# Attention scores as three products of rounded parts instead of one fp32 product

## The chip, the cores and the metric

One core of a Trainium2 chip. The metric is the device time of one execution of the whole kernel in microseconds.

## The reference

One encoder layer over 1536 tokens of 1024 features (a prompt of 512 and a sample of 1024), all in fp32:

```python
h = rms_norm(x, norm_mix_g); z = h @ w_in
u, v, q, k, va, gate_a, gate_b = split(z)
ya = spatial_gating_mixer(u, v, ...) @ w_proj_a
yb = window_attention(q, k, va, q_norm_g, k_norm_g, sink) @ w_proj_b
merged = sigmoid(gate_a) * ya + sigmoid(gate_b) * yb
x = x + merged @ w_out
x = x + hierarchical_moe(rms_norm(x, norm_ffn_g), ...)
```

In `window_attention` there are 8 query heads and 2 key heads of 128 features. q and k are normed and rotated. Each block of 128 queries sees the block of keys before it, its own and the one after it (|distance| <= 128), and each head has a sink logit in the softmax's sum:

```python
s = einsum('bqgrd,bkgd->bgrqk', qi, ki) * scale
s = where(valid, s, -1e30)
p = softmax(concatenate([s, sink_l], axis=-1))[..., :-1]
o = einsum('bgrqk,bkgd->bqgrd', p, vi)
```

## The kernel before

The mixers run for three groups of 512 tokens (`g` = 0, 1, 2; group 0 is the prompt, 1 and 2 are the halves of the sample), then the experts. Within a group TensorE goes through 18 panels of weights (`PANELS`; `p`), each with up to four tiles (`j`) of 24 products: k, v, two of q, two of gate b, two of the projection b, and so on. A large product is made of three: a number is split into a rounded part `hi` (fp32r) and the rest `lo`, and hi x hi, hi x lo and lo x hi are added up in PSUM. ScalarE writes `hi` (a copy to fp32r), VectorE subtracts it from the source and writes `lo`. For the weights this is done quarter by quarter of a panel (L728 and L984), one panel ahead.

Every engine has its order written out by hand as a loop over `(g, p, j)`, with semaphores between them. What concerns the attention:

- In the q panels (`PQ`, `PQ + 1`) TensorE turns the rotated k tiles (`kT_tile`) and then the first four of eight q tiles (`qT_tile`, `i` = 0 to 3) from token-major to feature-major, into the banks `aux[2]` and `aux[3]` by turns. ScalarE copies each from PSUM into `kT` and `qT`.
- In the gate panels (`PGB`, `PGB + 1`, eight tiles of 24 products, L532 to L534) the attention is woven in, in 32 units `s` (head `s // 4`, block `s % 4`), four or five a tile. TensorE's `attend(g, s)` makes the scores of unit s (L566, into `aux[s % 2]`), the transposes of the weights of unit s-3 (L573), and the products with v of unit s-5 (L585). A unit has 384 columns of scores, or 256 where a block has no neighbour on one side in the sequence.
- The q tiles `i` = 4 to 7 are turned inside gate tiles 0 to 2. `Q_STEPS = {0: {2: 4}, 1: {4: 5, 6: 6}, 2: {2: 7}}` says at which of the eight steps k of TensorE's tile. They go into the main bank that the next tile will use, `main[(tile + 1) % 2]`: i = 4 and 7 into `main[1]`, 5 and 6 both into `main[0]`.
- `gate_steps(p, j)` gives the order that ScalarE and VectorE follow in a gate tile. Tile 0: quarter, unit 0, i = 4, unit 1, unit 2, quarter, units 3 and 4. Tile 1: units 5 and 6, quarter, i = 5, unit 7, i = 6, units 8 and 9. Tile 2: unit 10, i = 7, unit 11, quarter, units 12 to 14. After its tile ScalarE takes the tanh of the gate (L948), which frees the main bank.
- For a unit VectorE adds the mask and takes the maximum (L1248, which frees the scores' bank), makes the bias (L1251), and copies the turned weights of unit s-3 (L1259); ScalarE takes the exponential (L819, L821); GpSimd makes the reciprocal of the sum and scales the weights (L1465 to L1469). After a head's fourth block ScalarE and VectorE split the output (L828, L1265).

In the kernel before only ScalarE has work with a turned q tile (`copy_qT`); VectorE passes over that step.

Of the kernel before, what the change touches and what calls it, by code (L numbers as in the profile page):

```python
# [23 lines left out]
P = 128  # L24
# [149 lines left out]
def mixers(nc, a, held):  # L174
# [7 lines left out]
    raw = [place(f"raw{i}", [P, 1024], F32, at["raw"] + 4096 * i) for i in range(NRAW)]  # L182
    kT = place("kT", [P, 6, NKV, P], F32, at["kT"])
    va = place("va", [P, 6, NKV * HD], F32, at["va"])
# [3 lines left out]
    rA, B, C, Dd, T1, T2 = (at[name] for name in ("A", "B", "C", "D", "T1", "T2"))  # L188
    qT = place("qT", [P, NH, G], F32, rA)
    oT_hi = place("oT_hi", [P, NH, G], F32R, rA)  # L190
# [67 lines left out]
    def sem(name):  # L258
# [17 lines left out]
        sem("rsk_ready"), sem("k_summed"), sem("k_roped"), sem("q_roped"), sem("rsq_ready"))  # L276
    kT_ps, kT_done, va_done, qT_ps, qT_done, halo_kept = (
        sem("kT_ps"), sem("kT_done"), sem("va_done"), sem("qT_ps"), sem("qT_done"), sem("halo_kept"))
    s_ps, s_masked, negm_ready, exp_done, rden_ready, p_ready, nsink_ready = (
# [32 lines left out]
    const_in = held["const_in"]  # L312
    pool_step, den_ready = sem("pool_step"), sem("den_ready")

    def quarter(i):
# [119 lines left out]
    def tensor(pe):  # L435
# [103 lines left out]
        def kT_tile(g, t):  # L539
            pe.wait_ge(k_roped, kv_at(g, t))  # L540
            bank = take(2 + t % 2, (kT_done, kv_at(g, t)))
            for h in range(NKV):
                mm = pe.transpose(bank[:, h * P:(h + 1) * P], kn[:, t, h * P:(h + 1) * P], ident)
            mm.then_inc(kT_ps, 1)

        def qT_tile(g, i):
            pe.wait_ge(q_roped, 8 * g + i + 1)
            bank = take_bank(q_bank(i), (qT_done, 8 * g + i + 1))
            for h in range(4):
                mm = pe.transpose(bank[:, h * P:(h + 1) * P], qn[:, i // GT, i % GT, h * P:(h + 1) * P], ident)  # L550
            mm.then_inc(qT_ps, 1)

        def attend(g, s):

            if s < NU:
                h, n = divmod(s, GT)
                ch = chunks(g, n)
                if s == 0:
                    pe.wait_ge(kT_done, KV_BASE[g] + len(KV_TILES[g]))
# [155 lines left out]
    def scalar(act):  # L715
# [114 lines left out]
        def copy_kT(g, t):  # L830
            act.wait_ge(kT_ps, kv_at(g, t))
            if g == 2:
                act.wait_ge(halo_kept, 1)
            if t == KV_TILES[g][0]:
                act.wait_ge(h2_out, 16 * GT * g)
            act.activation(kT[:, t + 1, :, :],
                           aux[2 + t % 2][:, 0:2 * P].rearrange("p (h q) -> p h q", h=2), ACT.Copy).then_inc(kT_done, 1)

        def copy_qT(g, i):
            act.wait_ge(qT_ps, 8 * g + i + 1)  # L840
            q, t = i // GT, i % GT
            act.activation(qT[:, 4 * q:4 * q + 4, t * P:(t + 1) * P],
                           q_bank(i)[:].rearrange("p (h q) -> p h q", h=4), ACT.Copy).then_inc(qT_done, 1)

# [132 lines left out]
    def vector(dve):  # L977
# [211 lines left out]
        def rotate_k(g, t, bank):  # L1189

            if g == 2 and t == KV_TILES[g][0]:
                dve.wait_ge(rope_k_ready, 1)
# [5 lines left out]
            st, cr = rotate(g, head_at(g, None, t), bank, NKV, rope_k[:, t, :, :])  # L1198
            dve.tensor_tensor(st, st, cr, ALU.add).then_inc(k_summed, 1)
# [19 lines left out]
        def rotate_q(g, q, j):  # L1219
# [10 lines left out]
            st, cr = rotate(g, head_at(g, q, j), main[j], 4, rope_q[:, j, :, :])  # L1230
            dve.tensor_tensor(qn[:, q, j, :].rearrange("p (h d) -> p h d", h=4), st, cr, ALU.add).then_inc(q_roped, 1)

        def attend(g, s):
# [54 lines left out]
        for g in range(NG):  # L1288
            for p, j in [(p, j) for p in range(POUT) for j in range(4)] + [w for w in work_of(g) if w[0] >= POUT]:
# [6 lines left out]
                if True:  # L1296
# [46 lines left out]
                    if g == 1 and p == PK:  # L1343
                        if j == 0:
                            norm_x(1, HALO)
                        if j == 3:
                            halo_lo()
                    if p in (PGB, PGB + 1):
                        for what, n in gate_steps(p, j):
                            if what == "unit":  # L1350
                                attend(g, n)
                            elif what == "split":
                                split_lo((g * NP + p + 1) * NQ + n)
                    if g and p == PPB and j == 1:
                        gate_tiles(g - 1)
# [61 lines left out]
    def gpsimd(pool):  # L1417
# [24 lines left out]

        def tables(at, n, which):
# [3 lines left out]
            pool.dma_start(rope[:, 0:n, :, :], a["rope"][:, at:at + n, :, :]).then_inc(landed, 16)  # L1447
            if True:
# [4 lines left out]
        def gain_tables(at, n, which):  # L1453
            rope, gain, landed, ready = {"k": (rope_k, gain_k, rope_k_in, rope_k_ready),
                                         "q": (rope_q, gain_q, rope_q_in, rope_q_ready)}[which]
            pool.wait_ge(landed, 128)
            pool.tensor_tensor(rope[:, 0:n, :, :], rope[:, 0:n, :, :],
                               gain.unsqueeze(1).to_broadcast([P, n, 2, HD]), ALU.mult).then_inc(ready, 1)
# [41 lines left out]
        for g in range(NG):  # L1500
# [12 lines left out]
            for s in range(NU):  # L1513
                weigh(g, s)
            if g == 1:
                tables(4, 4, "k")
                tables(4, 4, "q")

            if g == 1:
                pool.wait_ge(o_ps, NU * g + NU)  # L1520
                pool.tensor_copy(kT[:, 0:2, :, :], kT[:, GT:GT + 2, :, :])
                pool.tensor_copy(va[:, 0:2, :], va[:, GT:GT + 2, :]).then_inc(halo_kept, 1)
                gain_tables(4, 4, "k")
                gain_tables(4, 4, "q")

            if g < 2:
                if g == 0:
                    pool.wait_ge(rope_set, 6)
                else:
                    pool.wait_ge(rope_q_ready, 1)  # L1530
                    pool.wait_ge(rope_k_ready, 1)
                pool.dma_start(bsp, a["b_spatial"].to_broadcast([P, NH * P]).rearrange("p (g q) -> p g q", g=NH)).then_inc(bsp_in, 16)
# [858 lines left out]
```

## Time and profile before

| | |
|---|---|
| median of 3 runs | 2113.71 us (2113.36 to 2115.78) |
| the profiled execution | 2113.9 us, span 2112.1 us |
| granted TensorE clock | 0.997 of full |
| TensorE busy | 2086.8 us, 99% |
| VectorE / ScalarE / GpSimd busy | 61% / 51% / 22% |
| scores (L566), 96 units | 192 matmul records |

The profile is of one execution. The rows give the start, the length and the engine of an instruction. A matmul's length is its latency, and matmuls overlap; what one costs in the queue is the distance to the next start.

### The profile page before, as it was taken

Reading aid. Unit: us, or ns where it says so; the run is one execution under the profiler, and the core shown is the slowest. Engines: PE = TensorE matmul, PEld = TensorE weight load, DVE = VectorE, ACT = ScalarE, POOL = GpSimd, SP = SyncE. Lnnn points to the kernel's source line nnn. Section 1 sums busy time; section 2 is a strip of 40 time slices with the busy share of each in tenths; the row PEclk is TensorE's granted clock in tenths of the full one; section 3 lists DMA queues with packets and bytes.
Section 4 is the critical chain, followed back from the end, with each engine's and each line's share of the span. In section 5 each row is a group of like instructions: output and inputs, shape, how many; then the busy total and the mean of one; then the engine's idle time right before and its main releaser. Section 6 shows DMA issues by size and latency. Waiting matters only on the chain.

```text
span 2112.1 us, 30313 instructions
## 1 busy us (share of the span) xinstructions
PE 2086.8 (99%) x10284; PEld 1733.2 (82%) x10284; DVE 1278.4 (61%) x1651; ACT 1072.8 (51%) x1584; POOL 467.8 (22%) x653
## 2 busy tenths in 40 slices
PE   8999999999999999999999999999999999999997
PEld 7788888888788888897888888757888888888886
DVE  5664233465554233565553424369999999998995
ACT  4553333344542432345533332138888888887884
POOL 4251011210451011203510012002222222122321
PEclk9999999999999999999999999999999999999999
DMA  7312322443113322552123224487998689999892
GB/s 226 101 41 90 97 84 92 137 181 99 62 52 114 100 90 80 174 170 75 41 80 95 86 80 168 176 347 276 362 383 319 235 313 335 384 376 370 289 343 64
DMA packets 108658, 379.46 MB, mean 180 GB/s; under 512 B 13506, under 2 KB 19827, under 8 KB 82964
## 3 DMA queue, kind: packets, MB, share of 16 engines
q1 hardware_dynamic: 91812, 335.64, 43.9%
q0 software_dynamic: 16752, 42.56, 7.5%
q8 instruction: 59, 0.97, 0.2%
q14 instruction: 35, 0.29, 0.0%
HBM read 402.78 MB, written 34.60 MB: 207 GB/s over the span
## 4 chain that ended last, share of the span: by engine, by line
PE 50%; DMA 4%; DVE 1%; ACT 1%; issue 1%; POOL 0%; POOLq 0%; SPq 0%; ACTq 0%; DVEq 0%
PE main L532 3%; PE main L534 3%; PE main L533 3%; DMA held_wu<-w_up_e 3%; PE main L2008 3%; PE main L2010 3%; PE main L2009 3%; PE main L1996 3%; PE aux L1994 3%; PE main L1994 3%; PE main L1995 3%; PE aux L1996 3%; PE aux L1995 3%; PE main L520 2%; PE main L522 2%; PE main L521 2%
## 5 line engine op out<-in xcount | busy, mean ns | idle before, releaser
L984 DVE TENSOR_TENSOR w_lo<-raw,w_hi 128x1024 fp32r<-128x1024 f32 (+1 forms) x216 | 250.4, 1180 | 316.7 <-ACT w_hi L728 316.6
L728 ACT ACTIVATE w_hi<-raw 128x1024 fp32r<-128x1024 f32 (+1 forms) x216 | 211.5, 1005 | 143.4 <-PE main L534 73.9
L532 PE MATMUL main<-e_g_hi,w_hi 128*128 128x512 f32 x576 | 237.4, 412 | 0.0
L534 PE MATMUL main<-e_g_hi,w_lo 128*128 128x512 f32 x576 | 225.7, 392 | 0.0
L533 PE MATMUL main<-e_g_lo,w_hi 128*128 128x512 f32 x576 | 225.0, 391 | 0.0
L2137 DVE TENSOR_TENSOR e_d_lo<-held_wd,e_d_hi 128x2048 fp32r<-128x2048 f32 x76 | 173.8, 2289 | 52.1 <-ACT e_d_hi L2066 51.9
L520 PE MATMUL main<-w_hi,e_g_hi 128*128 128x512 f32 (+1 forms) x560 | 203.7, 364 | 1.2 <-DVE e_g_lo L998 0.6
L522 PE MATMUL main<-w_hi,e_g_lo 128*128 128x512 f32 (+1 forms) x560 | 200.1, 357 | 0.0
L521 PE MATMUL main<-w_lo,e_g_hi 128*128 128x512 f32 (+1 forms) x560 | 199.9, 357 | 0.0
L2137 DVE TENSOR_TENSOR e_u_lo<-held_wu,e_u_hi 128x2048 fp32r<-128x2048 f32 x76 | 173.4, 2284 | 14.0 <-ACT e_u_hi L2066 14.0
L2137 DVE TENSOR_TENSOR e_g_lo<-held_wg,e_g_hi 128x2048 fp32r<-128x2048 f32 x76 | 173.6, 2284 | 3.7 <-ACT e_g_hi L2066 3.7
L2066 ACT ACTIVATE e_u_hi<-held_wu 128x2048 fp32r<-128x2048 f32 x76 | 145.7, 1920 | 31.2 <-PE main L1996 15.9
L2066 ACT ACTIVATE e_d_hi<-held_wd 128x2048 fp32r<-128x2048 f32 x76 | 145.8, 1918 | 21.4 <-PE main L2010 11.5
L2066 ACT ACTIVATE e_g_hi<-held_wg 128x2048 fp32r<-128x2048 f32 x76 | 145.9, 1919 | 14.8 <-DMA held_wg<-w_gate_e 13.8
L534 PEld LDWEIGHTS main<-e_g_hi,w_lo 128*128 128x128 f32 x576 | 108.4, 188 | 23.3
L533 PEld LDWEIGHTS main<-e_g_lo,w_hi 128*128 128x128 f32 x576 | 109.1, 189 | 19.1
L532 PEld LDWEIGHTS main<-e_g_hi,w_hi 128*128 128x128 f32 x576 | 109.0, 189 | 18.8
L1994 PE MATMUL aux<-e_g_hi,e_xT_hi 128*128 128x512 f32 x304 | 122.2, 402 | 0.6 <-DVE e_xT_lo L2142 0.5
L2008 PE MATMUL main<-e_d_hi,e_hidT_hi 128*128 128x512 f32 x304 | 121.6, 400 | 0.7 <-DVE e_hidT_lo L2157 0.7
L819 ACT ACTIVATE pr<-sm,stat,rsq 128x384 f32<-128x384 f32 (+1 forms) x96 | 64.5, 671 | 111.7 <-DVE stat L1251 105.7
L520 PEld LDWEIGHTS main<-w_hi,e_g_hi 128*128 128x128 f32 x560 | 106.5, 190 | 16.2 <-DVE e_g_lo L998 1.0
L522 PEld LDWEIGHTS main<-w_hi,e_g_lo 128*128 128x128 f32 x560 | 106.4, 190 | 15.2
(360 smaller groups left out, 4704.4 us busy)
## 6 DMA issues: line engine op xcount, KB each, us to landing
held_wg<-w_gate_e SPq DMA_DIRECT2D x78, 1024.0 KB
held_wu<-w_up_e SPq DMA_DIRECT2D x78, 1024.0 KB
held_wd<-w_down_e SPq DMA_DIRECT2D x76, 1024.0 KB
raw<-w_in SPq DMA_DIRECT2D x120, 512.0 KB, 3.6
raw<-w_proj_b SPq DMA_DIRECT2D x24, 512.0 KB, 3.6
raw<-w_proj_a SPq DMA_DIRECT2D x24, 512.0 KB, 3.7
raw<-w_out SPq DMA_DIRECT2D x24, 512.0 KB, 4.1
raw<-w_in SPq DMA_DIRECT2D x24, 256.0 KB, 4.5
```

Source lines behind the costliest of these rows:

```text
L520: pe.matmul(bank[:, 0:n], stat_hi(k), hi[:, k, 0:n], start=(k == 0), stop=False)
L521: pe.matmul(bank[:, 0:n], stat_hi(k), lo[:, k, 0:n], start=False, stop=False)
L522: mm = pe.matmul(bank[:, 0:n], stat_lo(k), hi[:, k, 0:n], start=False, stop=(k == KT - 1))
L532: pe.matmul(bank[:], hi[:, k, :], mov_hi[:, k, :], start=(k == 0), stop=False)
L533: pe.matmul(bank[:], hi[:, k, :], mov_lo[:, k, :], start=False, stop=False)
L534: mm = pe.matmul(bank[:], lo[:, k, :], mov_hi[:, k, :], start=False, stop=(k == KT - 1))
L728: act.activation(hi, buf, ACT.Copy).then_inc(w_hi_done, 1)
L984: dve.tensor_tensor(lo, buf, hi.bitcast(F32), ALU.subtract).then_inc(w_split, 1)
L1994: pe.matmul(ps[:], xT_hi[:, k, :], hi[w][:, k, :], start=(k == 0), stop=False)
L2008: pe.matmul(ps_y[h][:], hidT_hi[:, k, :], hi["d"][:, k, c], start=(k == 0), stop=False)
L2066: act.activation(half(hi[w], h), half(raw[w], h), ACT.Copy).then_inc(hi_done[w], 1)
L2137: dve.tensor_tensor(half(lo[w], h), half(raw[w], h), half(hi[w], h).bitcast(F32), ALU.subtract).then_inc(lo_done[w], 1)
```

## The change

The scores become three products of rounded parts: q_hi x k_hi, q_hi x k_lo and q_lo x k_hi. ScalarE's copies of the turned tiles round to fp32r (`kT_hi`, `qT_hi`). VectorE gets a subtraction after each (`lo_k`, `lo_q`), which waits for ScalarE's copy of the same tile and writes `kT_lo` or `qT_lo`. TensorE's banks of turned tiles, and its first scores, wait for VectorE's `turned_lo` where they waited for ScalarE's copy. In a gate tile `lo_q` stands in the place that `gate_steps` has for the tile. `qT_lo` lies where `tb` grows later. `kT_lo` lies where the rope table of k lies, so GpSimd loads that table and multiplies it by the gains again after the units of groups 0 and 1.

```diff
+    qT_hi, qT_lo = place("qT_hi", [P, NH, G], F32R, rA), place("qT_lo", [P, NH, G], F32R, C)
+    kT_lo = place("kT_lo", [P, 5, NKV, P], F32R, arena.at)
     rope_k = place("rope_k", [P, 5, 2, HD])
...
         def kT_tile(g, t):
             pe.wait_ge(k_roped, kv_at(g, t))
-            bank = take(2 + t % 2, (kT_done, kv_at(g, t)))
+            bank = take(2 + t % 2, (turned_lo, head_at(g, None, t)))
...
         def qT_tile(g, i):
             pe.wait_ge(q_roped, 8 * g + i + 1)
-            bank = take_bank(q_bank(i), (qT_done, 8 * g + i + 1))
+            bank = take_bank(q_bank(i), (turned_lo, head_at(g, i // GT, i % GT)))
...
                 if s % 16 == 0:
-                    pe.wait_ge(qT_done, 8 * g + s // 4 + 4)
+                    pe.wait_ge(turned_lo, head_at(g, s // 16, 3))
                 bank = take(s % 2, (s_masked, NU * g + s + 1))
-                pe.matmul(bank[:, 0:len(ch) * P].rearrange("p (c q) -> p c q", c=len(ch)), qT[:, h, n * P:(n + 1) * P],
-                          kT[:, n + ch[0]:n + ch[-1] + 1, h // REP, :], start=True, stop=True).then_inc(s_ps, 1)
...
+                pe.matmul(scores, q_hi, k_hi, start=True, stop=False)
+                pe.matmul(scores, q_hi, k_lo, start=False, stop=False)
+                pe.matmul(scores, q_lo, k_hi, start=False, stop=True).then_inc(s_ps, 1)
...
+        def lo_k(g, t):
+            dve.wait_ge(turned_hi, head_at(g, None, t))
+            dve.tensor_tensor(kT_lo[:, lo_slot(g, t + 1), :, :], aux[2 + t % 2][:, 0:2 * P].rearrange("p (h q) -> p h q", h=2),
+                              kT_hi[:, t + 1, :, :].bitcast(F32), ALU.subtract).then_inc(turned_lo, 1)
+
+        def lo_q(g, i):
+            q, t = i // GT, i % GT
...
+            if i == GT:
+                dve.wait_ge(q_roped, 8 * g + 8)
+            dve.wait_ge(turned_hi, head_at(g, q, t))
+            to = (slice(None), slice(4 * q, 4 * q + 4), slice(t * P, (t + 1) * P))
+            dve.tensor_tensor(qT_lo[to], q_bank(i)[:].rearrange("p (h q) -> p h q", h=4), qT_hi[to].bitcast(F32),
+                              ALU.subtract).then_inc(turned_lo, 1)
...
+                    if p == PQ:
+                        if j in KV_TILES[g]:
+                            lo_k(g, j)
+                        if j == 3 and g == 1:
+                            lo_k(g, HALO)
+                    if p == PQ + 1:
+                        lo_q(g, j)
                     if p in (PGB, PGB + 1):
                         for what, n in gate_steps(p, j):
                             if what == "unit":
                                 attend(g, n)
                             elif what == "split":
                                 split_lo((g * NP + p + 1) * NQ + n)
+                            else:
+                                lo_q(g, n)
...
+            if g == 0:
+                tables(0, 5, "k", gains=False)
+                gain_tables(5, "k", 5)
             if g == 1:
-                tables(4, 4, "k")
+                then(pool.tensor_copy(kT_lo[:, 0:2, :, :], kT_lo[:, GT - 1:GT + 1, :, :]))
+                tables(GT + 1, GT - 1, "k", first=2)
```

## Rows read from the trace of the kernel before

**Rows 1.** The page: busy time of the engines, share of the span, instructions.

```profile
PE 2086.8 (99%) x10284; PEld 1733.2 (82%) x10284; DVE 1278.4 (61%) x1651; ACT 1072.8 (51%) x1584; POOL 467.8 (22%) x653
```

**Rows 2.** Busy time by stage: window, its length, busy us of each engine (instructions), clock.

```profile
91.90:136.50 44.60, 44.29 (x244) 35.35 (x243) 26.79 (x78) 26.20 (x76) 27.96 (x54) 1.00 0.16 48
...
1206.00:1212.00 6.00, 6.00 (x22) 4.82 (x22) 0.89 (x3) 0.63 (x1) 0.13 (x1) 0.78 0.17 67
```

**Rows 3.** Timeline of TensorE in gate tiles 0 to 2 of group 0: start, length.

```profile
101.98 0.91 PE L566 MATMUL aux<-kT,qT 128*128 128x384 f32 x2
...
104.94 0.81 PE L566 MATMUL aux<-kT,qT 128*128 128x384 f32 x2
105.59 0.38 PE L573 MATMUL main<-ident,pr 128*128 128x128 f32 x2
...
107.60 0.59 PE L566 MATMUL aux<-kT,qT 128*128 128x256 f32 x2
108.03 0.38 PE L573 MATMUL aux<-ident,pr 128*128 128x128 f32 x2
...
109.61 0.60 PE L550 MATMUL main<-ident,qn 128*128 128x128 f32 x4
...
116.99 0.60 PE L550 MATMUL main<-ident,qn 128*128 128x128 f32 x4
```

**Rows 4.** Groups of instructions by line and shape: the scores; busy us, mean ns.

```profile
L566 PE MATMUL aux<-kT,qT 128*128 128x384 f32 x128 | 52.2, 489 | 0.7 <-DVE stat L1248 0.7
...
L566 PE MATMUL aux<-kT,qT 128*128 128x256 f32 x64 | 19.0, 378 | 0.0
```

**Rows 5.** Timeline of TensorE: products of rounded parts, 256 columns and 512 columns.

```profile
38.07 0.28 PE L522 MATMUL main<-w_hi,e_g_lo 128*128 128x256 f32 x1
38.19 0.28 PE L520 MATMUL main<-w_hi,e_g_hi 128*128 128x256 f32 x1
...
242.18 0.39 PE L520 MATMUL main<-w_hi,e_g_hi 128*128 128x512 f32 x1
242.40 0.39 PE L521 MATMUL main<-w_lo,e_g_hi 128*128 128x512 f32 x1
```

**Rows 6.** Timeline of ScalarE in the same gate tiles.

```profile
97.05 0.57 ACT L842 ACTIVATE qT<-main 128x512 f32<-128x512 f32 x1
97.52 0.69 ACT L819 ACTIVATE pr<-sm,stat,rsq 128x384 f32<-128x384 f32 x1
...
99.28 1.04 ACT L728 ACTIVATE w_hi<-raw 128x1024 fp32r<-128x1024 f32 x1
...
112.95 0.57 ACT L828 ACTIVATE oT_hi<-aux 128x512 fp32r<-128x512 f32 x1
...
115.95 0.57 ACT L948 ACTIVATE tb<-main 128x512 f32<-128x512 f32 x1
```

**Rows 7.** Timeline of VectorE in the same gate tiles.

```profile
96.08 0.55 DVE L1248 CUSTOM_DVE_ANT_0 sm<-aux,mask 128x384 f32<-128x384 f32 x1
...
101.50 0.42 DVE L1248 CUSTOM_DVE_ANT_0 sm<-aux,mask 128x256 f32<-128x256 f32 x1
...
108.67 1.23 DVE L984 TENSOR_TENSOR w_lo<-raw,w_hi 128x1024 fp32r<-128x1024 f32 x1 [1.67 <-ACT w_hi L728]
109.81 0.42 DVE L1248 CUSTOM_DVE_ANT_0 sm<-aux,mask 128x256 f32<-128x256 f32 x1
...
113.55 0.69 DVE L1265 TENSOR_TENSOR oT_lo<-aux,oT_hi 128x512 fp32r<-128x512 f32 x1 [0.96 <-ACT oT_hi L828]
114.16 0.55 DVE L1248 CUSTOM_DVE_ANT_0 sm<-aux,mask 128x384 f32<-128x384 f32 x1
```

**Rows 8.** Groups by line: a rope table's multiply; waits: who, for whom, us, times, longest.

```profile
L1457 POOL TENSOR_TENSOR rope_q<-rope_q,gain_q 128x1024 f32<-128x1024 f32 x1 | 3.4, 3402 | 0.0
...
POOL rsv L1534 <- ACT junk L959: 271.6, 3, 96.0
```

More of the change, by code:

```diff
@@ L182, in mixers @@
     raw = [place(f"raw{i}", [P, 1024], F32, at["raw"] + 4096 * i) for i in range(NRAW)]
-    kT = place("kT", [P, 6, NKV, P], F32, at["kT"])
+    kT_hi = place("kT_hi", [P, 6, NKV, P], F32R, at["kT"])
     va = place("va", [P, 6, NKV * HD], F32, at["va"])
@@ L313, in mixers, with lo_slot @@
     pool_step, den_ready = sem("pool_step"), sem("den_ready")
+    def lo_slot(g, at):
+        return at - (g < 2)
     def quarter(i):
@@ L558, in attend @@
                 if s == 0:
-                    pe.wait_ge(kT_done, KV_BASE[g] + len(KV_TILES[g]))
                     pe.wait_ge(va_done, KV_BASE[g] + len(KV_TILES[g]))
@@ L563, in attend @@
                 if s % 16 == 0:
-                    pe.wait_ge(qT_done, 8 * g + s // 4 + 4)
+                    pe.wait_ge(turned_lo, head_at(g, s // 16, 3))
                 bank = take(s % 2, (s_masked, NU * g + s + 1))
-                pe.matmul(bank[:, 0:len(ch) * P].rearrange("p (c q) -> p c q", c=len(ch)), qT[:, h, n * P:(n + 1) * P],
-                          kT[:, n + ch[0]:n + ch[-1] + 1, h // REP, :], start=True, stop=True).then_inc(s_ps, 1)
+                scores = bank[:, 0:len(ch) * P].rearrange("p (c q) -> p c q", c=len(ch))
+                q_hi, q_lo = (x[:, h, n * P:(n + 1) * P] for x in (qT_hi, qT_lo))
+                at = lo_slot(g, n + ch[0])
+                k_hi, k_lo = kT_hi[:, n + ch[0]:n + ch[-1] + 1, h // REP, :], kT_lo[:, at:at + len(ch), h // REP, :]
+                pe.matmul(scores, q_hi, k_hi, start=True, stop=False)
+                pe.matmul(scores, q_hi, k_lo, start=False, stop=False)
+                pe.matmul(scores, q_lo, k_hi, start=False, stop=True).then_inc(s_ps, 1)
             if 0 <= s - 3 < NU:
@@ L835, in copy_kT @@
                 act.wait_ge(h2_out, 16 * GT * g)
-            act.activation(kT[:, t + 1, :, :],
-                           aux[2 + t % 2][:, 0:2 * P].rearrange("p (h q) -> p h q", h=2), ACT.Copy).then_inc(kT_done, 1)
+            act.activation(kT_hi[:, t + 1, :, :],
+                           aux[2 + t % 2][:, 0:2 * P].rearrange("p (h q) -> p h q", h=2), ACT.Copy).then_inc(turned_hi, 1)
         def copy_qT(g, i):
@@ L841, in copy_qT @@
             q, t = i // GT, i % GT
-            act.activation(qT[:, 4 * q:4 * q + 4, t * P:(t + 1) * P],
-                           q_bank(i)[:].rearrange("p (h q) -> p h q", h=4), ACT.Copy).then_inc(qT_done, 1)
+            act.activation(qT_hi[:, 4 * q:4 * q + 4, t * P:(t + 1) * P],
+                           q_bank(i)[:].rearrange("p (h q) -> p h q", h=4), ACT.Copy).then_inc(turned_hi, 1)
         def copy_va(g, t, bank):
@@ L1189, in rotate_k @@
         def rotate_k(g, t, bank):
-            if g == 2 and t == KV_TILES[g][0]:
-                dve.wait_ge(rope_k_ready, 1)
+            if g and t == KV_TILES[g][0]:
+                dve.wait_ge(rope_k_ready, g)
             if kv_at(g, t) > 2:
@@ L1197, in rotate_k @@
             dve.wait_ge(head_squared, head_at(g, None, t))
-            st, cr = rotate(g, head_at(g, None, t), bank, NKV, rope_k[:, t, :, :])
+            st, cr = rotate(g, head_at(g, None, t), bank, NKV, rope_k[:, t + (g == 2), :, :])
             dve.tensor_tensor(st, st, cr, ALU.add).then_inc(k_summed, 1)
@@ L1231, in rotate_q @@
             dve.tensor_tensor(qn[:, q, j, :].rearrange("p (h d) -> p h d", h=4), st, cr, ALU.add).then_inc(q_roped, 1)
+        def lo_k(g, t):
[4 more added lines that the diff above has]
+            q, t = i // GT, i % GT
+            if g == 0 and i == 0:
+                dve.wait_ge(pads_out, 2 * 16)
+            if i == GT:
[4 more added lines that the diff above has]
+                              ALU.subtract).then_inc(turned_lo, 1)
         def attend(g, s):
@@ L1441, in norm_f, with tables @@
             rms(rsf[:, t:t + 1], ssf[:, t:t + 1], 1, D).then_inc(rsf_ready, 1)
-        def tables(at, n, which):
+        def tables(at, n, which, first=0, gains=True):
             rope, gain, name, landed, ready = {"k": (rope_k, gain_k, "k_norm_g", rope_k_in, rope_k_ready),
                                                "q": (rope_q, gain_q, "q_norm_g", rope_q_in, rope_q_ready)}[which]
-            pool.dma_start(rope[:, 0:n, :, :], a["rope"][:, at:at + n, :, :]).then_inc(landed, 16)
-            if True:
+            pool.dma_start(rope[:, first:first + n, :, :], a["rope"][:, at:at + n, :, :]).then_inc(landed, 16)
+            if gains:
                 for dst, c in ((gain[:, 0, :], slice(0, HD)), (gain[:, 1, 0:HD // 2], slice(HD // 2, HD)),
@@ L1451, in tables, with gain_tables @@
                     pool.dma_start(dst, a[name][:, c].to_broadcast([P, dst.shape[-1]])).then_inc(landed, 16)
-        def gain_tables(at, n, which):
+        def gain_tables(n, which, loads, first=0):
             rope, gain, landed, ready = {"k": (rope_k, gain_k, rope_k_in, rope_k_ready),
                                          "q": (rope_q, gain_q, rope_q_in, rope_q_ready)}[which]
-            pool.wait_ge(landed, 128)
-            pool.tensor_tensor(rope[:, 0:n, :, :], rope[:, 0:n, :, :],
+            pool.wait_ge(landed, 16 * loads)
+            pool.tensor_tensor(rope[:, first:first + n, :, :], rope[:, first:first + n, :, :],
                                gain.unsqueeze(1).to_broadcast([P, n, 2, HD]), ALU.mult).then_inc(ready, 1)
@@ L1520, in gpsimd @@
                 pool.wait_ge(o_ps, NU * g + NU)
-                pool.tensor_copy(kT[:, 0:2, :, :], kT[:, GT:GT + 2, :, :])
+                pool.tensor_copy(kT_hi[:, 0:2, :, :], kT_hi[:, GT:GT + 2, :, :])
                 pool.tensor_copy(va[:, 0:2, :], va[:, GT:GT + 2, :]).then_inc(halo_kept, 1)
-                gain_tables(4, 4, "k")
-                gain_tables(4, 4, "q")
+                gain_tables(GT - 1, "k", 9, first=2)
+                gain_tables(4, "q", 8)
             if g < 2:
+                pool.wait_ge(rope_k_ready, g + 1)
                 if g == 0:
```

6 lines of the change are left out of this document (2 added, 4 removed).

## The prediction

> **What bounds the kernel now.** I read the page's busy table first: TensorE has work in 99% of the span, VectorE in 61% [rows 1]. So time is gained or lost only by what TensorE must issue, or by what makes it wait. Then I read the busy time by stage for the stretch in which the attention of a group of 512 tokens runs between the products of the two gate panels: of 44.6 us TensorE is idle for 0.31, VectorE for almost 18, ScalarE for 18, at a granted clock of 1.00 [rows 2]. The stretches of the other two groups read the same to 0.1 us. TensorE's records overlap there (each shows the latency of a product, not its place in the queue), so a price must be taken from the distance of one start to the next, in the timeline. Last I walked the timeline of ScalarE and VectorE through the first three gate tiles, because there the new subtractions meet the softmax chain. What is to be seen: this chain is a few tenths of a microsecond from TensorE at the start of a group, and about two microseconds from it later on.
>
> **What TensorE saves.** One unit (a head and a block of 128 queries) has its scores from one fp32 product that the hardware runs as two passes. A unit of 384 columns takes from 104.94 to 105.59, 0.65 us; one of 256 columns from 107.60 to 108.03, 0.43 us [rows 3]. There are 64 of the first kind and 32 of the second (the 192 matmul records of that line are two for each) [rows 4]. After the change each unit is three products of rounded parts. Such a product of 256 columns starts 0.12 us after the one before, one of 512 columns 0.22 to 0.23 [rows 5]; 384 columns are not shown. On the line between them it is 0.173, so 0.52 for three and 0.36 for three narrow ones. The bounds for 384 are the two rows: 0.12 each (0.36 a unit) and 0.227 each (0.68 a unit, dearer than now). I take the line, since the two known sizes fit a constant of 0.013 us and 2.4 columns a nanosecond, the upper of TensorE's two clock levels. Saved: 0.13 a wide unit, 0.07 a narrow one; 64 x 0.13 + 32 x 0.07 = 10.6 us in all, if nothing waits.
>
> The Trainium skill (TensorE: Matmul & The Clock Gate, "Back-to-back issue gap") gives N/2.4 + 2.5 ns for a warm product; the trace's 0.12 and 0.227 are each some 0.011 above it. By that rule a wide unit would cost 0.49 and a narrow one 0.33, 13.4 us would be saved instead of 10.6, and the forecast below would lie about 1.9 us lower (63 units after the last wait, 0.03 each).
>
> **What VectorE gets.** 24 subtractions of 128x512 from PSUM (the low part of q) and 12 of 128x256 (of k). The same form stands in the trace as the low part of the attention's output: 0.69 us, the next instruction 0.61 us after its start [rows 7]. That is 15 us for q, and at most 7 for k, in all 22 of the 800 us in which VectorE has nothing to do.
>
> - The k subtractions and the first four of q of each group lie in the two q panels. There VectorE's copy wait is for a ScalarE copy that ends over 3 us before the next tile is ready, and PSUM's banks are asked for again two tiles (some 12 us) later. Cost nothing; if that cover were gone it would be 0.6 us for each of 8 tiles of a group.
> - The other four of q (i = 4 to 7) lie inside the gate tiles, in VectorE's order ahead of a softmax unit. Here a wait is added, not only work: VectorE must wait until ScalarE has copied the turned tile, and everything behind it (the masked sum that frees the scores' bank, then ScalarE's exponential, GpSimd's weighing) waits too.
>
> **The walk through group 0.** Units are numbered 0 to 31; TensorE's scores of unit s wait for the masked sum of unit s-2, its transposes of unit s-3 for GpSimd's weights.
>
> 1. i = 4 stands between units 0 and 1. ScalarE copies that tile only behind unit 0's exponential, at 97.05, until 97.62 [rows 6]. VectorE masks unit 1 at 96.08 now [rows 7]. Then it can't before 97.7 + 0.61 = 98.3: 2.2 late. The exponential of unit 1 follows a wide masked sum by 0.9, so 99.2 for 97.52: 1.7 late (0.5 of the delay was spent on the copy anyway). What comes behind is back to back: ScalarE's rounding of a quarter of weights (99.28), VectorE's low part of it, the masked sum of unit 3 (101.50, ends 101.91). All 1.7 late. TensorE's scores of unit 5 start 0.06 after that masked sum ends, at 101.98 [rows 3], so they are already set by this chain: 103.7. The saved time of units 0 to 4 is lost in that wait.
> 2. i = 5 and i = 6 are turned into the same bank. TensorE turns i = 6 at 109.61 [rows 3]; from now on it must wait for VectorE's subtraction of i = 5. That one stands behind the low part of a quarter of weights, which starts at 108.67; the masked sum of unit 7, now straight behind it at 109.81 [rows 7], marks when VectorE is free. This chain starts at the scores of unit 6, which are 1.7 late less two saved units: 1.5. So VectorE is free at 111.3, subtracts until 112.0, TensorE turns i = 6 at 112.1: 2.5 late. It would have come at 111.0.
> 3. i = 6 stands between units 7 and 8. Masked sum of unit 7 at 111.9, its exponential at 112.7, copy of i = 6 at 113.5 to 114.1, subtraction, masked sum of unit 8 at 114.7, exponential 115.5, then the copy of the head's output (0.57, at 112.95 now), its low part, and the masked sum of unit 9 (114.16 now) at 117.6; exponential 118.5, and the tanh of gate tile 1, now at 115.95, at 119.4 to 119.9 [rows 6, 7]. The bank of i = 7 is free only then: TensorE turns it at 120.0 for 116.99 now [rows 3], 3.0 late; by itself it would be there at 119.1.
> 4. i = 7 stands between units 10 and 11. By the same sums the masked sum of unit 11 is due at 122.0, and TensorE ends its scores then: nothing more. From here on the chain has about 2 us of room in each unit, more than a subtraction could take, and none is left.
>
> Groups 1 and 2, walked the same way from their own timelines, are 1.7 and 1.4 late at unit 5, 2.0 and 2.0 at i = 6, and 2.5 and 2.3 at i = 7. Together 3.0 + 2.5 + 2.3 = 7.8 us late, with all savings up to there inside. Units 11 to 31 of the three groups are 41 wide and 22 narrow: 41 x 0.13 + 22 x 0.07 = 6.9 us back. **Sum: +0.9 us.**
>
> **The rest.** The rope table of k now shares its place with the low part of k and is loaded and multiplied again by GpSimd after the units of groups 0 and 1: a load of 640 KB at most, and a multiply of up to 1280 columns, 4.3 us by the 3.4 of 1024 columns. GpSimd then sits idle for 272 us in three waits before its next work (rsv) [rows 8]; uncovered it would cost that multiply and the load, in two groups. VectorE reads the table a whole group later. The copy of the kept low part (512 columns) is under 1 us in the same gap. Nothing on the path.
>
> The profiled execution is 2113.9 us (span 2112.1), the median 2113.71; +0.9 on the two gives 2114.8 and 2114.6. I say 2114.7.
>
> **Rivals.**
> - *The waits cost nothing, the saving stays.* If VectorE's wait at i = 4 to 7 is absorbed, TensorE keeps most of 10.6: 2103 to 2107. For it: VectorE is 40% idle in the stretch. Against it: unit 5 already starts 0.06 us behind its masked sum. 0.13.
> - *Half absorbed.* Only the first wait binds, the banks of steps 2 and 3 are free in time: 1.7 + 1.7 + 1.4 = 4.8 late, units 5 to 31 give back 8.9: -4, about 2109.7. 0.12.
> - *Slower: a 384-column product of rounded parts runs at the pace of a 512-column one.* Then a wide unit costs 0.68, saves nothing, and 7.8 + 41 x 0.03 - 22 x 0.07 gives +7.5: 2121. It is slower by over 4.2 us once such a product takes about 0.20 us. The 256-column row speaks against a fixed price; the moving k lies in three pieces, which speaks a little for it. 0.12.
> - *Slower by the clock.* At 1206 to 1212 the granted clock is 0.78 on average, after 32 products of 4 columns each; products of 512 columns then stand 0.43 apart until the clock is back, about 1.4 us lost [rows 2]. In each group TensorE now waits about 1.1, 1.0 and 0.5 us inside 8 us. If that drops the clock each time: +4 more, 2119. The waits of 0.3 to 0.4 us of now drop nothing. 0.06.
> - The forecast: 0.57.
>
> **The numbers.** A difference within 0.2% (4.2 us) can't be told from none. Faster by more: the first rival and a third of the second, with the skill's pace on top, 0.18. Slower by more: both slow ones, and 0.04 for the forecast with a delay undersized, 0.22. Same: 0.60. Range 2107 to 2120: it leaves out the wholly absorbed case below and the 512-pace above.
>
> **What the new profile would show.** Score records of three to a unit, starts 0.17 apart (wide) and 0.12 (narrow). VectorE waiting for ScalarE's qT copy ahead of the second unit of every group, 1.4 us, and masked sums of unit 1 2.2 us behind where they were from the stage's start. TensorE idle ahead of the scores of unit 3, the transposes of unit 1, the scores of unit 5, and ahead of the turned tiles i = 6 and 7: TensorE idle in the gate stretch up from 0.3 to some 3 us a group, while its work there falls by 3.1 to 3.7 us. The rest of the span keeps its length. Wrong would be: gate stretches shorter by over 2 us each, or 384-column products over 0.19 us apart, or a granted clock under 1.00 in those stretches.

## The result, and the profile after

The changed kernel takes 2119.44 us (median of 15 runs, 2116.27 to 2121.29), the kernel before 2114.48 us beside it (15 runs, 2113.24 to 2117.95). The ratio is 1.002, with a 95% interval from 1.0012 to 1.0027: slower by some 4.2 us, 2.5 to 5.7 (the two medians lie 5.0 apart). The forecast was 2114.7, or +0.9 us, in a range of 2107 to 2120. The profiled execution has a span of 2117.6 us at a granted clock of 0.995.

The page of the changed kernel, busy time of the engines, against [rows 1]: TensorE has 5.9 us less busy time in a span that is 5.5 us longer.

```profile
PE 2080.9 (98%) x10380; PEld 1744.5 (82%) x10380; DVE 1296.2 (61%) x1687; ACT 1073.1 (51%) x1584; POOL 485.6 (23%) x656
```

The same by stage, for the window of [rows 2] in the gate tiles of group 0 (length, then busy us of TensorE, its weight loads, VectorE, ScalarE, GpSimd, and the clock). TensorE is idle for 3.80 us where it was for 0.31. The clock is still 1.00.

```profile
91.90:136.50 44.60, 40.80 (x250) 35.17 (x249) 28.26 (x80) 23.91 (x67) 26.50 (x53) 1.00 0.16 48
```

Groups of instructions by line and shape in the changed kernel, against [rows 4]: busy us, mean ns of one, then the idle time of the engine just ahead of them and who ended it.

```profile
L576 PE MATMUL aux<-kT_hi,qT_hi 128*128 128x384 f32 x64 | 22.3, 348 | 2.3 <-DVE stat L1275 2.2
...
L557 PE MATMUL main<-ident,qn 128*128 128x128 f32 x48 | 7.4, 276 | 3.8 <-DVE qT_lo L1257 2.4 <-ACT tb L959 1.4
L557 PE MATMUL aux<-ident,qn 128*128 128x128 f32 x48 | 7.2, 272 | 0.0
...
L1257 DVE TENSOR_TENSOR qT_lo<-main,qT_hi 128x512 fp32r<-128x512 f32 x12 | 8.3, 688 | 12.0 <-ACT qT_hi L853 12.0
```

L576, L577 and L578 are the three products of a unit, L557 the turned q tile, L584 the transposes of weights. Those of the q panels (into `aux`) wait for nothing; those of the gate tiles (into `main`) wait 3.8 us. The timeline of TensorE in the gate tiles of group 0, against [rows 3] (start, length, then in brackets the idle time before it):

```profile
93.49 0.44 PE L576 MATMUL aux<-kT_hi,qT_hi 128*128 128x384 f32 x1 [0.45 <-DVE stat L1275]
93.76 0.34 PE L577 MATMUL aux<-kT_lo,qT_hi 128*128 128x384 f32 x1
93.94 0.34 PE L578 MATMUL aux<-kT_hi,qT_lo 128*128 128x384 f32 x1
94.11 0.39 PE L539 MATMUL main<-e_g_hi,w_hi 128*128 128x512 f32 x1
...
96.52 0.38 PE L576 MATMUL aux<-kT_hi,qT_hi 128*128 128x256 f32 x1 [0.85 <-DVE stat L1275]
...
97.89 0.28 PE L576 MATMUL aux<-kT_hi,qT_hi 128*128 128x256 f32 x1
98.01 0.28 PE L577 MATMUL aux<-kT_lo,qT_hi 128*128 128x256 f32 x1
98.13 0.28 PE L578 MATMUL aux<-kT_hi,qT_lo 128*128 128x256 f32 x1
99.45 0.55 PE L584 MATMUL main<-ident,pr 128*128 128x128 f32 x3 [1.04 <-POOL pr L1505]
...
101.29 0.44 PE L576 MATMUL aux<-kT_hi,qT_hi 128*128 128x384 f32 x1
...
109.79 0.63 PE L557 MATMUL main<-ident,qn 128*128 128x128 f32 x4 [0.91 <-DVE qT_lo L1257]
...
117.61 0.63 PE L557 MATMUL main<-ident,qn 128*128 128x128 f32 x4 [0.54 <-ACT tb L959]
```

The starts of 93.76, 93.94 and 94.11 give the pace of 384 columns, those of 97.89, 98.01 and 98.13 that of 256. The four waits behind unit 2 are those of unit 3, of the transposes of unit 1, and of the turned tiles i = 6 and i = 7.

VectorE in the same tiles, against [rows 7]: each subtraction of q (L1257), the wait ahead of it, and the masked sum (L1275) behind it.

```profile
95.30 0.69 DVE L1257 TENSOR_TENSOR qT_lo<-main,qT_hi 128x512 fp32r<-128x512 f32 x1 [1.56 <-ACT qT_hi L853]
95.91 0.55 DVE L1275 CUSTOM_DVE_ANT_0 sm<-aux,mask 128x384 f32<-128x384 f32 x1
...
100.82 0.41 DVE L1275 CUSTOM_DVE_ANT_0 sm<-aux,mask 128x256 f32<-128x256 f32 x1
...
108.96 0.68 DVE L1257 TENSOR_TENSOR qT_lo<-main,qT_hi 128x512 fp32r<-128x512 f32 x1
...
111.72 0.69 DVE L1257 TENSOR_TENSOR qT_lo<-main,qT_hi 128x512 fp32r<-128x512 f32 x1 [1.09 <-ACT qT_hi L853]
```

And ScalarE, against [rows 6]: the copy for i = 4 stands behind unit 0's exponential, that of unit 1 comes at 96.81.

```profile
94.62 0.58 ACT L853 ACTIVATE qT_hi<-main 128x512 fp32r<-128x512 f32 x1
96.81 0.71 ACT L830 ACTIVATE pr<-sm,stat,rsq 128x384 f32<-128x384 f32 x1 [1.61 <-DVE stat L1278]
```

The execution behind the rows of before started its attention 2.4 us later than this one, so those clocks can't be subtracted. A second profile of the unchanged kernel (`before2`) starts unit 0 at 89.46, the changed one at 89.47. Its TensorE has the scores of unit 5 and the turns of i = 6 and i = 7 at:

```profile
99.55 0.91 PE L566 MATMUL aux<-kT,qT 128*128 128x384 f32 x2
...
107.19 0.60 PE L550 MATMUL main<-ident,qn 128*128 128x128 f32 x4
...
114.57 0.60 PE L550 MATMUL main<-ident,qn 128*128 128x128 f32 x4
```

So group 0 of the changed kernel is 1.74 late at unit 5, 2.60 at i = 6, 3.04 at i = 7. Following the same instruction in both profiles to the end of the span gives the ledger of the 5.6 us by which these two spans (2112.0 and 2117.6) differ:

| stretch | lateness at its start, peak (i = 7), end | added |
|---|---|---|
| gate tiles, group 0 | 0.0, 3.04, 1.14 | 1.1 |
| boundary to group 1 | 1.14, -, 1.98 | 0.8 |
| gate tiles, group 1 | 1.98, 4.62, 2.31 | 0.3 |
| boundary to group 2 | 2.31, -, 3.35 | 1.0 |
| gate tiles, group 2 | 3.35, 6.28, 3.96 | 0.6 |
| a stretch at a lower granted clock, near 1210 | 3.96, -, 5.57 | 1.6 |
| the rest, the experts above all | 5.57, -, 5.56 | 0.0 |

The gates cost 2.1 us in all, the boundaries between the groups 1.9, the clock near 1210 another 1.6. The last row isn't quiet: the lateness swings there between 4.66 and 6.41 us, a second stretch at a lower clock near 1370 adds 1.7 of it, and shorter waits take it back. At a boundary TensorE waits to turn the rows of the next group's x; here the changed kernel's wait, then that of `before2`:

```profile
435.96 1.16 PE L478 MATMUL aux<-ident,xn 128*128 128x128 f32 x8 [1.61 <-DVE e_g_lo L1009]
```

and

```profile
433.92 1.16 PE L471 MATMUL aux<-ident,xn 128*128 128x128 f32 x8 [0.57 <-DVE e_g_lo L998]
```

### The profile page after: what moved, and what is told of

Read it like the earlier page. It is cut to its first block, busy times and chain, and to the rows that moved or that the text cites. A ratio compares the mean times of both kernels' runs of the same rounds, so it can differ in the third digit from the quotient of the medians.

```text
span 2117.6 us, 30548 instructions
## 1 busy us (share of the span) xinstructions
PE 2080.9 (98%) x10380; PEld 1744.5 (82%) x10380; DVE 1296.2 (61%) x1687; ACT 1073.1 (51%) x1584; POOL 485.6 (23%) x656
## 4 chain that ended last, share of the span: by engine, by line
PE 49%; DMA 4%; DVE 2%; ACT 1%; issue 1%; POOL 0%; POOLq 0%; SPq 0%; ACTq 0%; DVEq 0%
DMA held_wu<-w_up_e 3%; PE main L539 3%; PE main L541 3%; PE main L540 3%; PE main L2048 3%; PE main L2050 3%; PE main L2049 3%; PE main L2036 3%; PE aux L2034 3%; PE main L2034 3%; PE main L2035 3%; PE aux L2036 3%; PE aux L2035 3%; PE main L527 2%; PE main L529 2%; PE main L528 2%
## 5 line engine op out<-in xcount | busy, mean ns | idle before, releaser
L2050 PE MATMUL main<-e_d_hi,e_hidT_lo 128*128 128x512 f32 x304 | 118.8, 391 | 0.0
L2035 PE MATMUL aux<-e_g_lo,e_xT_hi 128*128 128x512 f32 x304 | 118.7, 390 | 0.0
```

Of the source, the lines that this page charges most:

```text
L2035: pe.matmul(ps[:], xT_hi[:, k, :], lo[w][:, k, :], start=False, stop=False)
```

## The experiments

All ratios below are to the unchanged kernel on the same chip, with their 95% intervals. Waits of TensorE are given beyond its normal pace from start to start, which adds some 0.2 us to the number in brackets.

**again.** The changed kernel once more, no edit: is the loss at the boundaries chance?

> The changed kernel with no edit, profiled and timed once more. In its first profile the gate stretches account for about 2.3 us of the loss (forecast 0.9), and at the two boundaries between groups TensorE waited 1.0 us longer each than in the profile of before, for rows of x that landed later. Theory A (the boundary waits are chance, they hang on when a load lands): the boundary waits of this profile differ from 1.8 and 1.6 us by several tenths, while the waits in the gate tiles repeat to 0.1 us; ratio to before 1.001 to 1.0025. Theory B (the change makes the boundaries worse): 1.8 and 1.6 us again.

Measured: 2117.73 us (12 runs, 2113.45 to 2120.63) for 2113.25, ratio 1.0019 [1.0011, 1.0028]. The waits in the gates of group 0 are 0.62, 1.02, 1.21, 1.08 and 0.73 us, each within 0.03 of the first profile. Those at the boundaries are 1.57 and 1.41 us, for 1.78 and 1.60. The gates repeat and the boundaries do within 0.2 us, so both belong to the program. What doesn't repeat is the end: followed as in the ledger, this profile is 3.63 us late after the gates of group 2 and 5.91 at 1500 to 1900 us, but only 3.17 at the end, where the other was 5.56. So the span of one profile can't be trusted to 2 us in the experts, and the size of the loss is taken from the many runs.

**order4.** VectorE's subtraction of i = 4 goes behind unit 2; all else, ScalarE's order too, stays.

```diff
+LO_BEHIND = {4: 2}
...
-                        for what, n in gate_steps(p, j):
+                        todo = gate_steps(p, j)
+                        for qi, qs in LO_BEHIND.items():
+                            if ("q", qi) in todo:
+                                todo.remove(("q", qi))
+                                todo.insert(todo.index(("unit", qs)) + 1, ("q", qi))
+                        for what, n in todo:
```

> Only VectorE's subtraction of q tile i = 4 is moved behind unit 2, so nothing in the softmax chain stands behind its wait. My theory (step 1 of the walk): masked sum of unit 1 back at its old place, the TensorE waits ahead of units 3 and of the transposes of unit 1 gone, unit 5 not late; the i = 6 turn still late by 0.7 and i = 7 by 1.2 us a group instead of 2.5 to 3.0. About 5 us faster than the changed kernel, near 2114 with before at 2114.5. Rival (VectorE's added work sets the time, not its place in the order): no change to the changed kernel, since the same instructions run.

Measured: 2111.94 us (11 runs, 2107.62 to 2113.21), ratio 0.9991 [0.9982, 1.0], 5.8 us under `again` on the same chip. TensorE's waits in group 0 (lines two further down than in the changed kernel):

```profile
94.91 0.44 PE L577 MATMUL aux<-kT_hi,qT_hi 128*128 128x384 f32 x1 [0.46 <-DVE stat L1276]
97.69 0.44 PE L585 MATMUL aux<-ident,pr 128*128 128x128 f32 x2 [0.25 <-POOL pr L1511]
109.52 0.63 PE L558 MATMUL main<-ident,qn 128*128 128x128 f32 x4 [0.93 <-DVE qT_lo L1258]
117.34 0.63 PE L558 MATMUL main<-ident,qn 128*128 128x128 f32 x4 [0.57 <-ACT tb L960]
```

This execution started its attention 1.4 us later. The waits of unit 3 and of the transposes of unit 1 are gone; those of i = 6 and i = 7 stand. Counted from the entry of each group, TensorE is 1.3, 0.9 and 1.0 us late at i = 7 for 3.0, 2.6 and 2.9 in the changed kernel. That is 5.3 us, nearly all that the move of one instruction gave. So step 1 of the walk is a cause of its own.

**bank5.** i = 5 is turned into `main[3]`, so that i = 6 needn't wait for its subtraction.

```diff
+        if i == 5:
+            return main[3]
```

> Only the bank of q tile i = 5 is changed, to a main bank that nothing else uses until unit 4's output, so the turn of i = 6 need not wait for the subtraction of i = 5. My theory (the ScalarE and VectorE chain through i = 6, the copy of head 0 and the tanh sets the turn of i = 7): the 1.1 us wait ahead of i = 6 goes, the wait ahead of i = 7 grows by nearly as much, time within 0.7 us of the changed kernel. Rival (the shared bank costs what its wait shows): 3 us faster than the changed kernel, 1 us a group.

Measured: 2118.68 us (8 runs, 2114.16 to 2120.55), ratio 1.0021 [1.001, 1.0032]. The wait of i = 6 is gone in all groups, and that of i = 7 grew from 0.70, 0.63 and 0.59 us to 1.84, 1.46 and 1.59; in group 0:

```profile
117.68 0.63 PE L559 MATMUL main<-ident,qn 128*128 128x128 f32 x4 [1.68 <-ACT tb L961]
```

Steps 2 and 3 are thus one chain: ScalarE's and VectorE's order through unit 9 sets when TensorE can go on, and removing one wait of it moves all of it to the next.

**best.** order4, bank5, i = 6 subtracted behind unit 8, i = 7 turned two steps later.

```diff
+LO_BEHIND = {4: 2, 6: 8}
-    Q_STEPS = {0: {2: 4}, 1: {4: 5, 6: 6}, 2: {2: 7}}
+    Q_STEPS = {0: {2: 4}, 1: {4: 5, 6: 6}, 2: {4: 7}}
+        if i == 5:
+            return main[3]
```

> i = 4 subtracted behind unit 2, i = 5 in the free main bank, i = 6 subtracted behind unit 8, i = 7 turned two steps later in its tile (k = 4). My theory: all added waits gone but about 0.3 us a group ahead of i = 7's bank; what is left is the saving of 0.13 us for a wide and 0.07 for a narrow unit from unit 5 on, 8.9 us: 2105 to 2107, ratio to before about 0.996. Rival (products of parts save less than the distances of their starts say): ratio 0.998 or more.

Measured: 2110.27 us (11 runs, 2106.92 to 2113.48), ratio 0.9986 [0.9977, 0.9995]: 3 to 5 us short of what I expected. A wait that I had overlooked takes the place of the others. i = 6 lies in the bank that gate tile 2 begins in, and its subtraction now stands behind unit 8's work:

```profile
114.02 0.50 PE L542 MATMUL main<-e_g_hi,w_hi 128*128 128x512 f32 x1 [1.17 <-DVE qT_lo L1260]
```

It is 1.33, 1.08 and 0.96 us in the three groups.

**before2.** The unchanged kernel, one more profile.

> The kernel before with no edit, profiled once more. Its first profile had TensorE waiting 0.8 and 0.5 us at the two boundaries between groups, where all five profiles of kernels with the new scores had 1.6 to 1.9 and 1.3 to 1.7. If that is chance of one profile: over 1.2 us at one boundary here. If the change makes them longer: 0.8 and 0.5 again.

Measured: 2113.91 us, span 2112.0, boundary waits of 0.74 and 0.37 us (0.79 and 0.51 in the first profile of it). So the longer waits of the changed kernel at the boundaries are no chance of one execution.

**noload.** Is it the reload of k's rope table? GpSimd fills the table with ones after group 0's units in place of loading it, so group 1's rotation of k isn't the reference's.

```diff
-                tables(0, 5, "k", gains=False)
-                gain_tables(5, "k", 5)
+                then(pool.memset(rope_k, 1.0))
+                gain_tables(5, "k", 4)
```

> The changed kernel, but after group 0's units GpSimd fills the place of k's rope table with ones instead of loading it (the rotation of k in group 1 is then not the reference's). Theory (the extra load on GpSimd's queue shifts how that queue's later loads are spread, so the rows of x for the next group land later): the wait at the first boundary falls from 1.6 to 1.9 us to about 0.8, and the time by 1 to 2 us. Rival (the load has nothing to do with it): 1.6 to 1.9 again, time as the changed kernel, ratio to before 1.001 to 1.003.

Measured: 2118.45 us (12 runs, 2113.17 to 2121.35) for 2113.58, ratio 1.0019 [1.001, 1.0028], the same ratio as `again`. The boundary waits are 1.06 (and 0.43 a little ahead of it) and 1.30 us. The load costs nothing that these runs can tell, and the boundary still loses 1.5 us in its two waits, so it is not their cause. (The kernel before had a load of this table after group 1 too, so the one after group 0 is the only load that was added.)

**one_product.** All of the change, but the scores from one fp32 product of the high parts; what the low parts would add to them is left out.

```diff
-                pe.matmul(scores, q_hi, k_hi, start=True, stop=False)
-                pe.matmul(scores, q_hi, k_lo, start=False, stop=False)
-                pe.matmul(scores, q_lo, k_hi, start=False, stop=True).then_inc(s_ps, 1)
+                pe.matmul(scores, q_hi.bitcast(F32), k_hi.bitcast(F32), start=True, stop=True).then_inc(s_ps, 1)
```

> The changed kernel with everything round the scores as it is, but one fp32 product of the high parts for each unit instead of three (the low parts are left out of the scores). It measures what the three products save behind the last wait, and shows the waits without the saving. My theory: TensorE gets to the turns of i = 6 and 7 later, so it waits less there, and past them loses 6.9 us over the changed kernel; with the saving of units 0 to 10 taken from waits only 0 to 2 us more: 2124 to 2127. Rival (the products of parts save little): under 2 us slower than the changed kernel.

Measured: 2121.92 us (6 runs, 2118.88 to 2124.62), ratio 1.0035 [1.0022, 1.0048]. Against the 1.0019 of `again` that is 3.4 us, less than I expected. The traces show why. Followed against the changed kernel, and counted from the entry of each group, this one is no more than 0.13 us later at i = 7: whatever the products of units 0 to 10 save, the waits swallow it. From i = 7 to the end of the gates it then falls behind by 1.92, 2.30 and 2.32 us, 6.5 in all, where I had forecast 6.9. What hides it lies outside the gates: its boundary waits are only 0.93 and 0.39 us (1.57 and 1.41 in `again`), and the stretch at lower clock near 1210 is half as long, 1.6 us less lost. By themselves the faster products are worth 10.1 us, by the paces above: 64 x (0.65 - 0.528) + 32 x (0.43 - 0.357). Of this, 3.5 us belong to units 0 to 10.

**best2.** i = 4 subtracted behind unit 2, i = 5 turned into `main[3]` at step 6 of gate tile 0 and subtracted behind unit 4, i = 6 turned at step 4 of tile 1, i = 7 at step 4 of tile 2.

```diff
+LO_BEHIND = {4: 2, 5: 4}
-    Q_STEPS = {0: {2: 4}, 1: {4: 5, 6: 6}, 2: {2: 7}}
+    Q_STEPS = {0: {2: 4, 6: 5}, 1: {4: 6}, 2: {4: 7}}
+        if i == 5:
+            return main[3]
```

> i = 4 subtracted behind unit 2; i = 5 turned at the end of gate tile 0 into the free main bank and subtracted behind unit 4; i = 6 turned alone in tile 1 at step 4; i = 7 at step 4 of tile 2. The kernel with i = 6 behind unit 8 still waited 1.3, 1.1 and 1.0 us for it ahead of gate tile 2, because that unit's output copy stands before it. My theory: these three waits go and nothing takes their place: 3 us faster than that kernel, ratio to before 0.9965 to 0.998. Rival (another wait takes their place, of the main banks by the tanh, or of unit 6's masked sum): no faster than it, 0.9985.

Measured: **2104.44 us** (6 runs, 2103.01 to 2108.71) for 2113.58, ratio 0.9955 [0.9943, 0.9968]. It beats the kernel before by 9 us and, by the two ratios, the changed one by some 13. Busy time in three equal windows, one in each group's gate tiles (as the columns of the stage view above), of the changed kernel:

```profile
89.40:134.60 45.20, 41.40 (x256) 35.77 (x255) 27.81 (x78) 25.15 (x73) 26.87 (x53) 1.00 0.16 47
541.00:587.00 46.00, 42.68 (x259) 36.74 (x257) 28.97 (x79) 24.31 (x69) 26.46 (x51) 1.00 0.15 46
983.00:1031.50 48.50, 44.97 (x268) 38.55 (x267) 29.38 (x80) 25.26 (x72) 26.73 (x51) 1.00 0.15 45
```

and of `best2`:

```profile
89.40:134.60 45.20, 44.73 (x280) 39.46 (x279) 30.36 (x86) 27.10 (x79) 29.36 (x57) 1.00 0.15 47
541.00:587.00 46.00, 45.55 (x285) 40.36 (x284) 31.62 (x88) 26.18 (x71) 30.22 (x59) 1.00 0.15 47
983.00:1031.50 48.50, 48.47 (x307) 43.44 (x307) 32.17 (x89) 28.67 (x77) 29.49 (x62) 1.00 0.15 45
```

TensorE's idle time falls from 3.80, 3.32 and 3.53 us to 0.47, 0.45 and 0.03, with VectorE doing more in the same time (it gets further down its list). The wait of about 0.62 us ahead of unit 2 is the only one left. In group 2 it ends at 982.71, just ahead of the window. Followed against `before2`, the gates of the three groups are 2.85, 3.35 and 3.25 us shorter: 9.4 of the 10.1 us that the products save. The boundary waits are still 1.62 and 1.55 us.

**before_pad.** The unchanged kernel with 80 waits that are long fulfilled at the head of TensorE's program. They shift the moments at which the loads of TensorE's instructions fall.

```diff
+        for _ in range(80):
+            pe.wait_ge(ones_set, 1)
```

> The kernel before with 80 waits added at the head of TensorE's program, on a semaphore that is set then, run while TensorE waits for its first data anyway. They change nothing but the place of every later instruction in TensorE's program. Theory (TensorE's 16 KB code loads are what delays the rows of x: in all eight profiles of kernels with three score products one starts 9.0 to 9.6 us after the first row load of the boundary and the third square of x starts at 16.8 to 17.2; in the two profiles of before, and in the one with a single product, it falls elsewhere and the third square starts at 15.8 to 16.1): the first boundary's code load moves from 17.3 to about 9.5 us and its TensorE wait from 0.75 to about 1.7 us; the second boundary's load moves by the same 8 us, away from 9, and its wait stays under 0.8. Rival (the new products or their load delay x): both waits as in the kernel before. The time itself may rise by at most 1 us.

Measured: 2114.6 us (10 runs, 2111.44 to 2117.38) for 2112.77, ratio 1.0007 [0.9997, 1.0016]. The first boundary's wait doubled, from 0.74 to 1.52 us; the second stayed, at 0.43:

```profile
436.72 1.17 PE L471 MATMUL aux<-ident,xn 128*128 128x128 f32 x8 [1.35 <-DVE e_g_lo L1000]
...
891.97 1.16 PE L471 MATMUL aux<-ident,xn 128*128 128x128 f32 x8 [0.26 <-DVE e_g_lo L1000]
```

**best2_pad.** best2 with 88 such waits, to move these loads off both boundaries.

> The reordered kernel that won 9 us, with 88 such waits at the head of TensorE's program. Theory (code loads): both boundaries' 16 KB loads move from 9.3 to about 1 us after the first row load, and both waits fall from 1.6 us to under 1.0: 1.5 us faster than without, ratio to before about 0.995. Rival: waits stay 1.6.

Measured: 2106.43 us (7 runs, 2102.88 to 2108.94), ratio 0.9971 [0.996, 0.9983]. No gain (the interval overlaps that of `best2`): the waits at the two places are gone, but others of 1.16 and 1.49 us stand ahead of the tiles before. The loads now start 1.7 and 3.9 us behind the issue of the rows, and now the first rows are late: the first square comes 10.5 and 10.8 us behind the issue, for 8.8 and 9.3 in `best2`. The third comes after 16.10 and 16.54.

## Why the prediction was right, and where it was short

*The saving.* 384 columns were put at 0.173 us from start to start and came at 0.176, 256 at 0.119. The saving is 10.1 us for the 10.6 forecast. The rival at the pace of 512 columns is dead. So is the one by the Trainium skill (TensorE: Matmul & The Clock Gate, "Back-to-back issue gap"). Its formula for a single warm product makes the estimate 0.1625 and 0.109 us, and both rows are above it by 0.01. Two records to a product in fp32 don't mean the price of two products of rounded parts: 0.65 and 0.43 us are 3.7 and 3.6 times 0.176 and 0.119. That is why three are cheaper than one.

*Step 1.* VectorE's wait is 1.56 us (1.4 said), unit 1's masked sum 2.26 late (95.91 for 93.65 in `before2`; 2.2 said), unit 5 1.74 late (1.7 said). Only the place of the idle time is partly wrong: unit 3 and the transposes of unit 1 take it, 1.02 and 1.20 us of it, and unit 5 then comes with less than 0.1 to wait. `order4` shows that this step is real and can be undone alone.

*Steps 2 and 3.* In group 0 2.60 late at i = 6 and 3.04 at i = 7, for 2.5 and 3.0. Groups 1 and 2, less their lateness at entry, are 2.29 and 2.68 late at i = 6 (2.0 and 2.0 said), and 2.64 and 2.93 at i = 7 (2.5 and 2.3 said). The three peaks sum to 8.6 us for 7.8. Nearly all of the difference is group 2. `bank5` shows that the two steps are one chain, as the walk has it. *Step 4* holds: nothing waits after i = 7 in the gates.

*What comes back.* 1.90, 2.31 and 2.32 us, 6.5 for the 6.9 said. `one_product`, which takes the faster products out and leaves the rest, loses the same 6.5 us in the same places. With the peaks the gates cost 8.6 - 6.5 = 2.1 us for the 0.9 forecast.

*The rest.* This is the term that failed: "The rest of the span keeps its length." The k subtractions and the reload cost nothing, as said (no wait ahead of the turned tiles in `aux`; `noload`). But two things outside the gates have moved: the boundaries, +1.9 us (below), and the stretch at lower clock near 1210, +1.6 in this pair of profiles. Gates and boundaries alone make 4.0, about the 4.2 of the many runs. That the clock adds nothing there isn't shown: the mean clock of the changed kernel's runs is 0.9964 for 0.9971 of the kernel before in `again` and 0.9964 for 0.9966 in `noload`, and among the runs of one of these kernels 0.001 less goes with 1.2 to 1.8 us more. By these numbers I estimate 0.3 to 1.2 us of the 4.2 for it. So the likeliest case was the right one, by its mechanism, and short by some 3 us in size: 1.2 in the gates, 1.9 at the boundaries. "Same" holds only by the 0.2% that the prediction had set as its line: the interval, 0.12% to 0.27%, reaches past it and leaves zero out. The rival of the granted clock in the gates was wrong: it is 1.00 there in every profile, with waits of 1.0 to 1.2 us.

*The waits cost nothing, the saving stays*: no, but `best2` shows that what decides it is where a few steps stand, not how much VectorE has to do. *Half absorbed*: no, the banks of steps 2 and 3 did bind. What it reaches, -9 us, lies inside that rival's gain of 7 to 11.

## What to carry to other kernels

An instruction added to an engine that is 40% idle is priced by its place in that engine's order: four of them, 0.7 us each, made TensorE up to 3 us late in each group, because they waited for a copy and held the step that frees a bank. Moving one of them gave back 1.8 us a group (`order4`). Put it behind the work that others wait for, and walk the whole chain again after each such move, since the next late step takes over (`bank5`, `best`). Where a bank is shared, its next user is also a reader to be walked.

## What the runs showed of the hardware

**Loads of an engine's own program.** At a boundary GpSimd starts the load of the next rows of x, and ScalarE squares them as they land. From that issue to the third square took, with ScalarE's wait for the rows in brackets, 17.11 us in the changed kernel (issued at 409.41):

```profile
426.52 1.06 ACT L754 ACTIVATE junk<-xn 128x1024 f32<-128x1024 f32 x1 [5.70 <-DMA xn<-x_all]
```

and 16.05 us in the kernel before (issued at 410.69):

```profile
426.74 1.06 ACT L743 ACTIVATE junk<-xn 128x1024 f32<-128x1024 f32 x1 [4.89 <-DMA xn<-x_all]
```

Over both boundaries of all profiles without padding there are two kinds. Where a load of 16 KB on the instruction queue starts 9.0 to 9.6 us behind the issue, the third square comes after 16.8 to 17.2 us (`again`, `order4`, `bank5`, `best`, `best2`, `noload` and the changed kernel: seven profiles, not the eight that the expectation of `before_pad` says). Where none starts between issue and square, it comes after 15.8 to 16.1 us (the kernel before, `before2`, `one_product`). The DMA queues of the changed kernel in 418.00 to 423.00 (packets, MB, share of 16 engines):

```profile
q0 software_dynamic: 400, 1.52, 79.3%
q1 hardware_dynamic: 395, 0.38, 22.9%
q8 instruction: 1, 0.02, 1.4%
```

`before2` has no such load there:

```profile
q0 software_dynamic: 423, 1.60, 83.9%
q1 hardware_dynamic: 351, 0.33, 20.2%
```

The change lengthens TensorE's program: the changed kernel has 60 such loads, the kernel before and `one_product` have 59. Padding in TensorE's program alone (`before_pad`) makes all 59 start 0.4 to 8.6 us earlier than in the kernel before, so I take them for TensorE's. With the change one falls into the stretch in which x is awaited. `before_pad` shows the effect with nothing but padding. Its load starts at +14.6 us, the third square comes after 16.81, the wait doubles; at its second boundary, with the loads at -11.6 and +17.9, neither moves. Padding shifted the load by only 3 us where I expected 8, so I can't aim it. In `best2_pad` loads at +1.7 and +3.9 us go with a wait at another place. Why one packet of 16 KB costs the rows 1 us stays open; the traces show the pair, not what is held.

**The clock.** Near 1210 and 1370 the granted clock falls to the lower of its two levels (1.2 for 2.4 GHz) for a few microseconds, in both kernels. Window, length, busy us, and the clock, of the changed kernel:

```profile
1200.00:1225.00 25.00, 25.00 (x135) 21.91 (x134) 6.11 (x10) 6.52 (x9) 3.84 (x3) 0.86 0.14 43
```

of `before2`:

```profile
1200.00:1225.00 25.00, 25.00 (x139) 21.83 (x140) 7.93 (x11) 5.43 (x8) 3.85 (x3) 0.93 0.20 63
```

and of `order4`:

```profile
1200.00:1225.00 25.00, 25.00 (x146) 21.95 (x146) 7.93 (x11) 6.18 (x10) 3.85 (x3) 1.00 0.20 64
```

The products issued there are the same in all. The stretch is 6.8 us long at each of the two places in the changed kernel, `again`, `bank5` and `noload`, 3.4 us in the kernel before and `before2`. In `order4` it is absent at both, but one of 3.4 us stands near 1450. `before_pad`, the kernel before with nothing but padding, has 6.8 us near 1210, none near 1370, and 3.4 near 1450; `best2_pad` has none at the three places. So one and the same work has it or not with a few microseconds of lateness, and I count it as a matter of when these products fall and not of the change. No run here aimed at it, and it stays open.
